# Filler matmuls taken out of the two routing stretches of a two-block kernel

## The chip, the cores and the metric

One core of a Trainium2 chip runs the whole program. The metric is the device time of one execution in microseconds (us), the lower the better.

## The reference, cut to what matters

A first block (attention, short convolution, two dense feed-forward layers) is followed by a second block of two layers. Each of those mixes the sequence, closes with a layer norm, and sends the 256 tokens through a mixture of 16 experts in 4 groups:

```
x = post_norm(x, mixed @ w_o[layer], ln_mix_g[layer], ln_mix_b[layer])
probs_g = softmax(xf @ w_group + b_group);        p_top, g_idx = top_k(probs_g, 1)
logits_e = (xf @ w_router + b_router).reshape(T, 4, 4)     # the chosen group's four
w_top, e_local = top_k(softmax(in_group), 2);     w_top = w_top / sum(w_top)
h = silu(einsum('td,edf->tef', xf, w_gate)) * einsum('td,edf->tef', xf, w_up)
y = einsum('tef,efd->td', h * gates[:, :, None], w_down)
```

All of it is float32; D is 1024, an expert is 256 wide.

## The kernel before

Every engine has its own instruction stream, written out by hand, with semaphores between them. The large products are done with each operand split into a high and a low part and three matmuls (`mm3`, L2436 to L2438). Weights stream in units of 1 MB; ScalarE (ACT, L735) makes the high part of a unit, VectorE (DVE, L1485) the low part, up to three units ahead of TensorE (PE).

An expert stage (`after_norm`, `router`, `moe` on PE) begins where the last product of the closing output projection ends. The order of PE in it is:

- eight small matmuls for the router's bias (L3027), then the transposes of the normed tokens (L3045), the first half of them after `scaled0`, the second after `x_ready` (DVE L2107). ACT copies the transposed rows out (`h_high`, L846), DVE makes the low parts (`h_low`, L1607) in four pieces, and each piece lets PE start two of eight steps of the router (L3064, L3065);
- the router's sums go to DVE (L2127) and come back to PE to be turned (L3073); PE then makes the slot numbers (L3088, L3089). DVE picks the best two of each group, and the last step of that (L2139) lets PE sum the uses of the experts (L3093). DVE (L2155 to L2166) derives the classes from the sums, PE counts the places (L3100 to L3105), DVE builds the selection matrices `sel_r` (L2178), and PE gathers the tokens of each group by matmuls with them (`gather`, L3122): 32 instructions, of which the first 16 release DVE (L2330) to scale the first gathered rows. ACT (L1282) and DVE (L2301) split these, and then `gate_up(0)` can begin.

The rest of `moe` runs 19 tiles of expert work (`gate_up`, `turn`, `down`), 36 large matmuls each.

In the waits of that order PE runs fillers: `keep_busy(count, bank)` multiplies `ones` by `ident` into an unused bank, at L2536.

```
for _ in range(count):
    pe.matmul(ps[:, bank, 0:P], ones[:, :], ident[:, :], start=True, stop=True)
```

Each is two instructions in the trace. There are 135 such fillers in the program. In the stretch between the end of the closing projection and the gathers there are 5, 3, 2, 1, 1, 1, 2, 14, 7 and 6 of them, in this order, 42 for each of the two expert stages.

Of the kernel before, what the change touches and what calls it, by code (L numbers as in the profile page):

```python
# [100 lines left out]
def build(nc, A, out):  # L101
    ctx = ExitStack()
    with ctx:
# [214 lines left out]
        def ln_cols(kind, layer):  # L318

            o = C_LN + 32 * kind + 8 * layer  # L320
            return cols[:, o:o + 8], cols[:, o + 16:o + 24]
# [2108 lines left out]
        def _(pe):  # L2430
# [3 lines left out]
            def mm3(o, h1, l1, h2, l2, start, stop):  # L2434

                pe.matmul(o, h1, h2, start=start, stop=False, skip_group_check=True)  # L2436
                pe.matmul(o, h1, l2, start=False, stop=False, skip_group_check=True)  # L2437
                return pe.matmul(o, l1, h2, start=False, stop=stop, skip_group_check=True)  # L2438
# [18 lines left out]
            def bank_of_h(fresh, k):  # L2457

                if fresh and k % 2 == 0:
                    pe.wait_ge(h_ready, hr.up())  # L2460
# [72 lines left out]
            def keep_busy(count, bank):  # L2533

                for _ in range(count):
                    pe.matmul(ps[:, bank, 0:P], ones[:, :], ident[:, :], start=True, stop=True)  # L2536
# [367 lines left out]
            def mem_block(q, b, pair):  # L2904

                if b == 0:
                    pe.wait_ge(l_split, lsp.up())
                u, tok = n[0] % SPL, slice((b - 2) * P, (b - 1) * P)
                for k in range(UK):
                    m_h, m_l, w_h, w_l = mem_h[:, UK * q + k, :], mem_l[:, UK * q + k, :], wh[u][:, k, :], wl[u][:, k, :]  # L2910
                    first, last = q == k == 0 and b % 2 == 0, q == 1 and k == UK - 1
                    if b < 2:
                        cs = slice(b * P, (b + 1) * P)
                        i = mm3(ps[:, pair, b * S:(b + 1) * S], w_h[:, cs], w_l[:, cs], m_h, m_l, first, last)
                    else:
                        i = mm3(ps[:, pair + 1, (b - 2) * S:(b - 1) * S], m_h[:, tok], m_l[:, tok], w_h[:, 256:512], w_l[:, 256:512], first, last)
                if b == 3:
                    i.then_inc(unit_used, 1)
                    used.up()
                    n[0] += 1  # L2920
                    lin[0] += q
# [100 lines left out]
            def after_norm(count, router_bias_of=None):  # L3022
                if router_bias_of is not None:
                    pe.wait_ge(row_loaded, (208, 336)[router_bias_of])
                    shift = ln_cols(0, router_bias_of)[1]
                    for k in range(KT):
                        i = pe.matmul(ps[0:20, 2, P:P + 1], rw[:, k, :], shift[:, k:k + 1], start=k == 0, stop=k == KT - 1,  # L3027
                                      skip_group_check=True)
                    i.then_inc(router_shift, 1)
                    keep_busy(5, 0)  # L3030
                else:
                    pe.wait_ge(mem_back, 32)
                    pe.wait_ge(lin_evac, evac.up())
                    for b in range(4):
                        mem_block(0, b, 0)
                for t in range(TT):
                    if t:
                        pe.wait_ge(x_ready, count)
                    else:
                        pe.wait_ge(scaled0, sc0.up())  # L3040
                        pe.wait_ge(x1_summed, sc0.value())
                    for g in (0, 2, 1, 3) if router_bias_of is None else range(4):
                        for k in range(2):
                            c = (2 * g + k) * P
                            i = pe.transpose(ps[:, 4 + g, k * S + t * P:k * S + (t + 1) * P], xs[:, t, c:c + P], ident[:, :])  # L3045
                        if t:
                            i.then_inc(xt_ready, 1)
                            xt.up()
                    if t == 0:
                        if router_bias_of is None:  # L3050
                            mem_block(1, 0, 0)
                        else:
                            keep_busy(3, 0)
                if router_bias_of is None:
                    for b in range(1, 4):
                        mem_block(1, b, 0)

            def router():

                keep_busy(2, 0)  # L3060
                pe.wait_ge(rw_low, rwlr.up())
                for k in range(KT):
                    bank_of_h(True, k)
                    pe.matmul(ps[0:40, 1, 0:S], rwr[:, k, :], hh[:, k, :], start=k == 0, stop=False, skip_group_check=True)  # L3064
                    i = pe.matmul(ps[0:20, 1, 0:S], rwh[:, k, :], hl[:, k, :], start=False, stop=k == KT - 1, skip_group_check=True)  # L3065
                    if k in (1, 3, 5):
                        keep_busy(1, 0)
                i.then_inc(router_sums, 1)
                rsum.up()
                keep_busy(2, 0)  # L3070
                pe.wait_ge(sums_out, rsum.value())
                for t in range(TT):
                    i = pe.transpose(ps[:, 3, 40 * t:40 * t + 40], router_out[:, t * P:(t + 1) * P], ident[0:40, 0:40])  # L3073
                i.then_inc(router_turned, 1)
# [7 lines left out]
            def moe():  # L3082
                first_tri, all_ones = mstrict[:, 0:P], ones[:, :]

                def sort_in():

                    pe.wait_ge(row_loaded, 208)
                    pe.matmul(ps[:, 2, 0:P], all_ones, first_tri, start=True, stop=False, skip_group_check=True)  # L3088
                    pe.matmul(ps[:, 2, 0:P], all_ones, ident[:, :], start=False, stop=True, skip_group_check=True)  # L3089
                    keep_busy(14, 0)  # L3090
                    pe.wait_ge(group_ready, grp.up())
                    for t in range(TT):
                        i = pe.matmul(ps[:, 3, 176:176 + NEXP], all_ones, uses[:, t, :], start=t == 0, stop=t == 1, skip_group_check=True)  # L3093
                    i.then_inc(use_sums, 1)
                    uss.up()
                    keep_busy(7, 0)
                    pe.wait_ge(class_ready, uss.value())
                    c0, c1 = classes[:, 0, :], classes[:, 1, :]
                    p0, p1 = ps[:, 3, 80:88], ps[:, 3, 88:96]
                    pe.matmul(p0, first_tri, c0, start=True, stop=False, skip_group_check=True)  # L3100
                    pe.matmul(p1, all_ones, c0, start=False, stop=False, skip_group_check=True)
                    pe.matmul(p1, first_tri, c1, start=False, stop=False, skip_group_check=True)
                    for o in (p0, p1):
                        pe.matmul(o[:, GRP:2 * GRP], all_ones, c0[:, 0:GRP], start=False, stop=False, skip_group_check=True)
                        i = pe.matmul(o[:, GRP:2 * GRP], all_ones, c1[:, 0:GRP], start=False, stop=o is p1, skip_group_check=True)  # L3105
                    i.then_inc(pos_ready, 1)
                    psr.up()
                    keep_busy(6, 0)
                    pe.wait_ge(sel_ready, sel.up(2))
                    pe.wait_ge(rows_high, rhi.up())  # L3110
                    for k0 in (0, UK):
                        for low in (False, True):
                            if low:
                                pe.wait_ge(rows_low, rlo.up())
                            for k in range(k0, k0 + UK):
                                gather(k, 0, low)

                def gather(k, w0, low):

                    part = rows_l[k // UK][:, k % UK] if low else rows_h[:, k]  # L3120
                    for t in range(TT):
                        i = pe.matmul(gather_bank(k), part[:, t, :], sel_r[t][:, w0 * P:(w0 + 2) * P],  # L3122
                                      start=not low and t == 0 and k % 2 == 0, stop=low and t == 1, skip_group_check=True)
                    if low and k % 2:
                        i.then_inc(gathered, 1)
                        gth.up()
# [123 lines left out]
                scatter(GRP)  # L3250

            after_norm(5, 0)
            router()
            moe()
            flip[0] = 0
# [120 lines left out]
```

## Time and profile before

| | |
|---|---|
| median of 3 runs | 1380.94 us (1378.62 to 1382.7) |
| profiled execution, its own time | 1378.74 us |
| its span, first to last instruction | 1377.1 us |
| PE busy | 1316.7 us, 96% of the span |
| DVE busy | 1033.0 us, 75% |
| ACT busy | 750.0 us, 54% |
| mean granted TensorE clock | 0.988 of full speed |

The engines overlap, so their shares don't add up. A filler counts as busy. The granted clock is 1.00 at 2.4 GHz and 0.50 at 1.2 GHz. A matmul record lasts longer than the distance to the next one, since matmuls are pipelined: the distance between starts is the rate, the duration tells when its result is there.

### The profile page before, as it was taken

To read this page: it belongs to the slowest core of one execution; us is meant where nothing else is said; L and a number is where in the kernel's file an instruction comes from. 1 tells how busy PE (TensorE), PEld (TensorE's weight loads), DVE (VectorE), ACT (ScalarE), POOL (GpSimd) and SP (SyncE) were. 2 spreads that over 40 slices of the span, in tenths; PEclk is the share of its full clock that TensorE was granted. 3 is DMA by queue.
4 is the path that set the end of the run, shared out by engine and by line. 5 is a ranking of instruction groups with operands and counts; after the bars stand their busy time and mean duration, and the time that the engine had idled before them with its cause. 6 is when DMAs were issued, how large, how long until landed. Compare 5 with 4: busy or idle time off the path is not lost.

```text
span 1377.1 us, 19426 instructions
## 1 busy us (share of the span) xinstructions
PE 1316.7 (96%) x7436; PEld 1130.2 (82%) x7436; DVE 1033.0 (75%) x1121; ACT 750.0 (54%) x772; POOL 79.2 (6%) x83
## 2 busy tenths in 40 slices
PE   4999999999999999999999999999999989999996
PEld 4988778888899778888999888878889968887884
DVE  7888878888777774544676767899896366789997
ACT  2665533333444544443383456867766565777773
POOL 0000000000000000000000010000111200000001
PEclk9999999999899999999999999999999999999998
DMA  9997589998685476557433344999995622699991
GB/s 357 387 322 242 181 268 309 309 308 273 214 275 184 147 252 209 182 187 244 154 126 119 123 139 136 318 320 351 349 370 189 190 70 66 203 317 318 352 336 62
DMA packets 204686, 325.63 MB, mean 236 GB/s; under 512 B 9328, under 2 KB 142128, under 8 KB 204096
## 3 DMA queue, kind: packets, MB, share of 16 engines
q1 hardware_dynamic: 191024, 272.52, 58.9%
q0 software_dynamic: 13584, 52.03, 11.1%
q8 instruction: 54, 0.88, 0.3%
q14 instruction: 24, 0.20, 0.0%
HBM read 321.36 MB, written 3.15 MB: 236 GB/s over the span
## 4 chain that ended last, share of the span: by engine, by line
PE 83%; DVE 9%; ACT 3%; DMA 2%; issue 1%; SPq 0%; POOL 0%; ACTq 0%; DVEq 0%; POOLq 0%
PE ps L2436 24%; PE ps L2438 23%; PE ps L2437 23%; DVE w_low L1485 3%; PE ps L2979 2%; ACT w_high L735 2%; PE ps L2536 1%; PE ps L2815 1%; PE ps L3122 1%; DMA mem_t_low<-mem_kept_low 1%; DMA raw<-in_w_qkv 1%; PE ps L2547 1%; PE ps L3226 1%; DVE h_low L2301 1%; PE ps L3170 1%
## 5 line engine op out<-in xcount | busy, mean ns | idle before, releaser
L1485 DVE TENSOR_TENSOR w_low<-raw,w_high 128x2048 fp32r<-128x2048 f32 (+1 forms) x248 | 575.9, 2327 | 216.8 <-ACT w_high L735 214.5
L735 ACT ACTIVATE w_high<-raw 128x2048 fp32r<-128x2048 f32 (+1 forms) x248 | 472.7, 1907 | 292.5 <-PE ps L2438 270.0
L2436 PE MATMUL ps<-w_high,h_high 128*128 128x512 f32 (+1 forms) x872 | 344.8, 395 | 8.7 <-DVE h_low L1625 4.5
L2438 PE MATMUL ps<-w_high,h_low 128*128 128x512 f32 (+1 forms) x872 | 337.8, 387 | 0.0
L2437 PE MATMUL ps<-w_low,h_high 128*128 128x512 f32 (+1 forms) x872 | 337.8, 387 | 0.0
L2436 PEld LDWEIGHTS ps<-w_high,h_high 128*128 128x128 f32 x872 | 164.6, 189 | 42.8 <-issue 7.2
L2438 PEld LDWEIGHTS ps<-w_high,h_low 128*128 128x128 f32 x872 | 164.7, 189 | 34.1
L2437 PEld LDWEIGHTS ps<-w_low,h_high 128*128 128x128 f32 x872 | 164.9, 189 | 31.1 <-issue 0.2
L2436 PE MATMUL ps<-h_high,w_high 128*128 128x256 f32 x592 | 172.0, 291 | 3.0 <-DVE h_low L1625 3.0
L2438 PE MATMUL ps<-h_high,w_low 128*128 128x256 f32 x592 | 168.1, 284 | 0.0
L2437 PE MATMUL ps<-h_low,w_high 128*128 128x256 f32 x592 | 168.1, 284 | 0.0
L2436 PE MATMUL ps<-w_high,act_high 128*128 128x512 f32 x336 | 133.9, 398 | 5.3 <-DVE act_low L2315 5.3
L2438 PE MATMUL ps<-w_high,act_low 128*128 128x512 f32 x336 | 131.0, 390 | 0.0
L2437 PE MATMUL ps<-w_low,act_high 128*128 128x512 f32 x336 | 130.9, 390 | 0.0
L2436 PEld LDWEIGHTS ps<-h_high,w_high 128*128 128x128 f32 x592 | 114.2, 193 | 6.2 <-issue 5.7
L2437 PEld LDWEIGHTS ps<-h_low,w_high 128*128 128x128 f32 x592 | 114.3, 193 | 1.0 <-issue 1.0
L2438 PEld LDWEIGHTS ps<-h_high,w_low 128*128 128x128 f32 x592 | 114.1, 193 | 0.0
L2436 PEld LDWEIGHTS ps<-w_high,act_high 128*128 128x128 f32 x336 | 63.1, 188 | 25.7 <-DVE act_low L2315 12.1
L2438 PEld LDWEIGHTS ps<-w_high,act_low 128*128 128x128 f32 x336 | 63.1, 188 | 13.5
L2437 PEld LDWEIGHTS ps<-w_low,act_high 128*128 128x128 f32 x336 | 63.1, 188 | 12.2
L1548 DVE SCALAR_TENSOR_TENSOR scratch<-scratch,silu_c 128x512 f32<-128x512 f32 x70 | 52.6, 752 | 3.7 <-DMA scratch<-in_w_ada 1.2
L1548 DVE SCALAR_TENSOR_TENSOR features<-scratch,silu_c,features 128x512 f32 (+1 forms) x70 | 52.6, 752 | 2.5
(419 smaller groups left out, 1422.8 us busy)
## 6 DMA issues: line engine op xcount, KB each, us to landing
raw<-in_w_down SPq DMA_DIRECT2D x120, 512.0 KB, 4.8
raw<-in_w_gate_up SPq DMA_DIRECT2D x88, 512.0 KB, 5.5
scratch<-in_w_ada POOLq DMA_DIRECT2D x40, 1024.0 KB, 5.6
raw<-in_w_gate SPq DMA_DIRECT2D x76, 512.0 KB, 5.0
raw<-in_w_up SPq DMA_DIRECT2D x76, 512.0 KB, 6.2
raw<-in_w_qkv SPq DMA_DIRECT2D x24, 512.0 KB, 16.4
raw<-in_w_o SPq DMA_DIRECT2D x24, 512.0 KB, 4.7
raw<-in_w_in SPq DMA_DIRECT2D x24, 512.0 KB, 5.6
```

The source lines that it names most:

```text
L735: act.activation(wh[u % SPL][:, :, 0:w], raw[u % RAW][:, :, 0:w], ACT.Copy).then_inc(h_split, 1)
L1485: dve.tensor_tensor(wl[u % SPL][:, :, 0:w], raw[u % RAW][:, :, 0:w], wh[u % SPL][:, :, 0:w].bitcast(F32), ALU.subtract).then_inc(l_split, 1)
L1548: i = dve.scalar_tensor_tensor(acc, w, s, acc, ALU.mult, ALU.add)
L2301: dve.tensor_tensor(window_h(hl, w)[:, ks, :], in_windows[:, w, ks, :], window_h(hh, w)[:, ks, :].bitcast(F32), ALU.subtract).then_inc(win ...
L2436: pe.matmul(o, h1, h2, start=start, stop=False, skip_group_check=True)
L2437: pe.matmul(o, h1, l2, start=False, stop=False, skip_group_check=True)
L2438: return pe.matmul(o, l1, h2, start=False, stop=stop, skip_group_check=True)
L2536: pe.matmul(ps[:, bank, 0:P], ones[:, :], ident[:, :], start=True, stop=True)
L2547: i = pe.matmul(ps[:, bank, 4 * c + q:4 * c + q + 1], acc_of(layer, 6 * which + c)[:, q * P:(q + 1) * P], ones[:, 0:1], start=True, stop=True)
L2815: i = pe.transpose(ps[:, 2, k * S + t * P:k * S + (t + 1) * P], Z[:, 512 + t * FW + k * P:512 + t * FW + (k + 1) * P], ident[:, :])
L2979: i = pe.matmul(ps[:, o + j // 2, c:c + P], kk[:, h, tok], (qd if l else q)[:, h, tok], start=True, stop=True)
L3122: i = pe.matmul(gather_bank(k), part[:, t, :], sel_r[t][:, w0 * P:(w0 + 2) * P], start=not low and t == 0 and k % 2 == 0, stop=low and t = ...
```

## The change

The fillers of that stretch are taken out, in both expert stages. Nothing takes their place, and no wait, bank or other instruction is altered. The fillers elsewhere in the program (51 of 135) stay, the eleven ahead of the last `down` of an expert stage among them.

```
                     i.then_inc(router_shift, 1)
-                    keep_busy(5, 0)
...
-                    if t == 0:
-                        if router_bias_of is None:
-                            mem_block(1, 0, 0)
-                        else:
-                            keep_busy(3, 0)
+                    if t == 0 and router_bias_of is None:
+                        mem_block(1, 0, 0)
...
             def router():
-                keep_busy(2, 0)
                 pe.wait_ge(rw_low, rwlr.up())
                 for k in range(KT):
...
-                    if k in (1, 3, 5):
-                        keep_busy(1, 0)
                 i.then_inc(router_sums, 1)
                 rsum.up()
-                keep_busy(2, 0)
                 pe.wait_ge(sums_out, rsum.value())
...
                     pe.matmul(ps[:, 2, 0:P], all_ones, ident[:, :], start=False, stop=True, skip_group_check=True)
-                    keep_busy(14, 0)
                     pe.wait_ge(group_ready, grp.up())
...
                     uss.up()
-                    keep_busy(7, 0)
                     pe.wait_ge(class_ready, uss.value())
...
                     psr.up()
-                    keep_busy(6, 0)
                     pe.wait_ge(sel_ready, sel.up(2))
```

## Rows read from the trace of the kernel before

**Rows 1.** The page: span, PE's busy time, granted clock in 40 slices.

```profile
span 1377.1 us, 19426 instructions
...
PE 1316.7 (96%) x7436; PEld 1130.2 (82%) x7436; DVE 1033.0 (75%) x1121; ACT 750.0 (54%) x772; POOL 79.2 (6%) x83
...
PEclk9999999999899999999999999999999999999998
```

**Rows 2.** The fillers' line, in each expert stage: ns min/median/max, first and last start.

```profile
L2536 PE MATMUL ps<-ident,ones x84: 270/275/377, 814.8 to 831.8; 128*128 128x128 f32 x84
...
L2536 PE MATMUL ps<-ident,ones x84: 270/275/377, 1152.6 to 1169.8; 128*128 128x128 f32 x84
```

**Rows 3.** Timeline of PE, first expert stage: start, us, work, [idle before].

```profile
816.93 0.83 PE L2536 MATMUL ps<-ident,ones 128*128 128x128 f32 x6
...
819.84 0.28 PE L3064 MATMUL ps<-h_high,router_parts 128*40 128x256 f32 x1 [0.56 <-DVE h_low L1607]
...
820.19 0.28 PE L3065 MATMUL ps<-h_low,router_parts 128*20 128x256 f32 x1
...
822.26 0.28 PE L3065 MATMUL ps<-h_low,router_parts 128*20 128x256 f32 x1
...
823.90 3.29 PE L2536 MATMUL ps<-ident,ones 128*128 128x128 f32 x28
827.03 0.52 PE L3093 MATMUL ps<-scratch,ones 128*128 128x16 f32 x4
827.40 1.81 PE L2536 MATMUL ps<-ident,ones 128*128 128x128 f32 x14
829.04 0.30 PE L3100 MATMUL ps<-scratch 128*128 128x8 f32 x2
...
830.53 1.58 PE L2536 MATMUL ps<-ident,ones 128*128 128x128 f32 x12
832.46 0.39 PE L3122 MATMUL ps<-act_high,rows_high_part 128*128 128x256 f32 x1 [0.35 <-DVE act_low L2178]
...
834.36 0.28 PE L3122 MATMUL ps<-act_low,rows_low_part 128*128 128x256 f32 x1
...
837.28 0.50 PE L2436 MATMUL ps<-w_high,h_high 128*128 128x512 f32 x1 [0.72 <-DVE h_low L2301]
```

**Rows 4.** Timeline of DVE, the same stretch.

```profile
816.87 0.82 DVE L2107 TENSOR_SCALAR x_rows<-x_rows,stats 128x1024 f32<-128x1024 f32 x1
...
819.00 2.48 DVE L1607 TENSOR_TENSOR h_low<-ps,h_high 128x512 fp32r<-128x512 f32 x4 [1.01 <-ACT h_high L846]
...
826.14 0.19 DVE L2139 TENSOR_TENSOR scratch<-scratch 128x32 f32<-128x32 f32 x1
...
828.72 0.17 DVE L2166 TENSOR_TENSOR scratch<-scratch 128x8 f32<-128x8 f32 x1
...
831.73 0.68 DVE L2178 TENSOR_TENSOR act_low<-ps,scratch 128x512 fp32r<-128x512 f32 x1
...
834.76 1.00 DVE L2330 TENSOR_SCALAR features<-ps,cols 128x256 f32<-128x256 f32 x2 [1.22 <-PE ps L3122]
```

**Rows 5.** Stretches of PE: length, busy (instructions), granted clock, DMA share, GB/s.

```profile
163.90:167.20 3.30, 3.30 (x9) 0.50 0.00 0
167.30:170.00 2.70, 2.70 (x13) 1.00 0.35 55
...
358.40:361.80 3.40, 3.40 (x18) 0.50 0.81 235
```

**Rows 6.** Timeline of PE ahead of two falls of the clock.

```profile
163.11 0.47 PE L2436 MATMUL ps<-w_high,h_high 128*128 128x512 f32 x1 [2.26 <-DVE h_low L1625]
...
355.64 4.30 PE L2547 MATMUL ps<-ones,features 128*128 128x1 f32 x32
359.80 3.65 PE L2523 MATMUL ps<-ident,rows 128*128 128x128 f32 x16
```

**Rows 7.** Timeline of PE in the first expert stage's later part.

```profile
906.33 0.50 PE L2436 MATMUL ps<-w_high,act_high 128*128 128x512 f32 x1 [1.95 <-DVE act_low L2315]
```

More of the change, by code:

```diff
@@ L3029, in after_norm @@
                     i.then_inc(router_shift, 1)
-                    keep_busy(5, 0)
                 else:
@@ L3048, in after_norm @@
                             xt.up()
[L3049 to L3053, printed above, removed]
+                    if t == 0 and router_bias_of is None:
+                        mem_block(1, 0, 0)
                 if router_bias_of is None:
@@ L3058, in router @@
             def router():
-                keep_busy(2, 0)
                 pe.wait_ge(rw_low, rwlr.up())
@@ L3065, in router @@
                     i = pe.matmul(ps[0:20, 1, 0:S], rwh[:, k, :], hl[:, k, :], start=False, stop=k == KT - 1, skip_group_check=True)
-                    if k in (1, 3, 5):
-                        keep_busy(1, 0)
                 i.then_inc(router_sums, 1)
                 rsum.up()
-                keep_busy(2, 0)
                 pe.wait_ge(sums_out, rsum.value())
@@ L3089, in sort_in @@
                     pe.matmul(ps[:, 2, 0:P], all_ones, ident[:, :], start=False, stop=True, skip_group_check=True)
-                    keep_busy(14, 0)
                     pe.wait_ge(group_ready, grp.up())
@@ L3095, in sort_in @@
                     uss.up()
-                    keep_busy(7, 0)
                     pe.wait_ge(class_ready, uss.value())
@@ L3107, in sort_in @@
                     psr.up()
-                    keep_busy(6, 0)
                     pe.wait_ge(sel_ready, sel.up(2))
```

## The prediction

> **What bounds the kernel now.** I read the page first. TensorE (PE) is busy for 96% of the span and its granted clock is at nine tenths or more in 39 of 40 slices [rows 1], so on the whole the kernel ends when PE ends, and PE runs at 2.4 GHz nearly throughout. But a filler counts as busy, so in the two stretches of the change this share says nothing. There I read the fillers' own line: 84 instructions, two per filler, in each stretch, spread over 17.0 and 17.2 us [rows 2]. Then came the timelines of PE and VectorE (DVE) side by side [rows 3, 4]. The reader is to see a hand-over from engine to engine: PE turns rows, DVE splits them, PE sums the router, DVE picks, PE sums, DVE sorts, PE counts, DVE builds the selection, PE gathers. Each waits for the one before it, so this chain is the path, and a microsecond in it is a microsecond at the end: nothing large can start on PE until `gate_up(0)` at 837.28 [rows 3]. Last I read the granted clock around every place where PE had been quiet [rows 5 to 7].
>
> **The change, first what it gives back.** A filler is worth something only where it ends after the wait that it fills.
> - The 5 and the 3 fillers around the first transposes: the second transposes need DVE's L2107, which ends at 816.87 + 0.82 = 817.69 [rows 4]; the 3 end at 816.93 + 0.83 = 817.76 [rows 3], within a hand-over of it. 0.
> - The 2 ahead of the router end before h_low is there: PE still waits 0.56 us before 819.84 [rows 3]. 0.
> - The three single ones inside the router: DVE delivers a piece every 2.48 / 4 = 0.62 [rows 4]. The first group of four matmuls starts at 819.84 and ends at 820.19 + 0.28 = 820.47, so it takes 0.63. The fourth could start three pieces later, at 821.70, and end at 822.33; it ends at 822.26 + 0.28 = 822.54 [rows 3]. Gain 0.21.
> - The 2 behind the router cover DVE's step L2127 and the way back. 0.
> - The 14: L3093 starts at 827.03 [rows 3], and DVE's L2139 ends at 826.14 + 0.19 = 826.33 [rows 4]. A hand-over from DVE to PE takes 0.05 (L2178 ends at 832.41, the gather starts at 832.46). Gain 827.03 - 826.38 = 0.65.
> - The 7: L3100 starts at 829.04, L2166 ends at 828.72 + 0.17 = 828.89 [rows 3, 4]. Less the hand-over, gain 0.10.
> - The 6: PE is idle for 0.35 us behind them before 832.46 [rows 3]. 0.
>
> Together 0.21 + 0.65 + 0.10 = 0.96 us per stage, 1.9 us for both (the second stage has the same pattern, as many records in the same time [rows 2]).
>
> **What it takes away.** Without fillers, PE has nothing of size between its slot numbers, done at about 823.6 (they end where the 14 begin), and the gathers near 832: 8 us with 4 + 14 instructions of 4 to 16 columns. What does the granted clock do then? Three rows:
> - The transposes end near 160.85, PE is idle for 2.26 us and starts again at 163.11 [rows 6]. At 163.9, 3.0 us after the quiet began, the clock is at 0.50, and it is back at 1.00 at 167.3, 4.2 us after the restart [rows 5].
> - From 355.64 on PE runs 32 matmuls of one column back to back, never idle [rows 6]. From 358.4 the clock is at 0.50 [rows 5], 2.8 us after they began: small instructions do not hold it.
> - Before 906.33 PE is idle for 1.95 us between large matmuls [rows 7], and the clock holds.
>
> So a quiet of 8 us with only small matmuls in it should bring the clock to 1.2 GHz, some 3 us after 823.6, thus about 826.5, where L3093 stands. I take this as the likeliest case. It then stays down until about 4 us behind the start of the gathers. The price, per stage:
> - L3093: 4 instructions take 827.40 - 827.03 = 0.37, 0.11 each at some distance [rows 3]. At half clock the distance is 0.213: sixteen transposes took 3.65 from the first start to the last end, 15 distances and one duration of about 0.42 [rows 6]. Four times 0.10, and about 0.1 for a later end, is 0.5 if all are slow, 0 if none is. I take 0.25.
> - L3100 to L3105: 14 instructions from 829.04 to 830.53, 0.106 each [rows 3]. 13 distances of 0.107 more, and 0.1 for the last one's longer duration: 1.5.
> - The first 16 gathers: the first starts at 832.46, the sixteenth at 834.36, 0.12 apart when the first one's delay is taken off [rows 3]. 15 x (0.213 - 0.120) = 1.4, and 0.14 for the last one's duration (0.42 against 0.28): 1.54. At half clock they last 3.4 us, less than the 4.2 us that the clock took to come back, so all sixteen pay. If it comes back after 2 us, only nine do, 0.85.
> - The other 16 gathers lie beside DVE's and ACT's work on the first rows: L2330 starts at 834.76 and `gate_up` at 837.28, 2.52 us [rows 3, 4]. With the clock back during them they need about 2.4. If that cover were gone, by a clock that stays down through them all, they would cost 0.6 more.
> - The transposes and the router lie before the fall; were the clock down in the router too, its groups of four would take 0.85 each where DVE delivers one every 0.6, 1.0 more.
>
> Loss 0.25 + 1.5 + 1.54 = 3.3; bounds 2.3 and 4.9. Net 3.3 - 0.96 = 2.3 us per stage, 4.6 us for the two. Nothing later gives it back: the weights for the stage are in place before it and their splits wait for PE's use of the units, so the whole expert stage moves with `gate_up(0)`. What is late next is that start, and with it every tile.
>
> On idle gaps the row above shows a fall with a gap of only 2.26 us. The Trainium skill, "TensorE: Matmul & The Clock Gate", section "Why this matters for your kernels", tells the reader to avoid gaps of more than about 3 us between bursts of matmuls. No single gap in the changed kernel would be that long (about 2.6, 1.4 and 1.8 us by the timelines), so by the rule the sum would be -1.9 and not +4.6. The row of 163.11 and the one-column row speak against it, and I go by them.
>
> **The rivals.**
> - *The clock holds.* The hand-overs do keep PE doing something every 2 us or so, and a gap of 1.95 us was harmless [rows 7]. Then only the 0.96 per stage counts: 1380.9 - 1.9 = 1379.0, not slower. It decides where the small matmuls count as work; the one-column row says that they don't. The rule of the Trainium skill named above would give this. Chance 0.08.
> - *The clock falls late or in one stage only.* If in one stage it falls only after L3105, or is back before the gathers are half done, that stage comes out near 0 to +0.8, and the sum near +2.5: 1383.4. Chance 0.15.
> - *A further fall in the expert stages.* The quiet of 1.95 us before 906.33 [rows 7] and its like in the second stage just hold the clock now, while 2.26 us did not [rows 6]. When everything before them moves by 2 to 4 us against whatever the clock goes by, one of them may tip. That is 3.4 us at half clock [rows 5], 1.7 us at most of PE's work, less what DVE's own pace would have cost anyway; I take 1.3. Sum +5.9: 1386.8. Chance 0.25.
> - *The change does nothing.* That would need gains and losses to cancel, with the fall only for L3093 and the counts: within the second case.
>
> **How the numbers follow.** The profiled execution took 1378.74 us, 1.64 around its span; with +4.6 it would be 1383.3. The median of the runs is 1380.94, 2.2 above it, so the number is given for the median: 1380.9 + 4.6 = 1385.5. My forecast, one fall in each stage and none beside, has 0.52, with its own range +3.0 to +6.0 from the bounds per stage. The low end of the range is the late fall with a repeat's spread, +0.8 (1381.7), the high end a further fall with the upper costs, +7.6 (1388.5); outside lie the case of a holding clock and little else. A measurement of this kernel tells 0.3% or 4.1 us from no change. Of the forecast's 0.52, some 0.32 lies above 4.1; of the further fall's 0.25, 0.23; of the rest 0.01. Slower 0.56; faster needs over 4.1 us where only 1.9 are to be had, 0.02; the same 0.42.
>
> **What would show it.** In the profile of the changed kernel: a granted clock of 0.50 from about 826 to about 837 and again about 1166 to 1178; L3100 to L3105 0.213 apart; sixteen gathers in about 3.5 us where they took 2.2; the last router matmul 0.2 earlier; L3093 at most 0.05 behind L2139; DVE's durations unchanged. I am wrong if the clock reads 1.00 there, if it falls already in the transposes, or if the expert stages behind shrink or grow by more than a microsecond.

## The result and the profile after

| kernel | median, us | lowest to highest | runs |
|---|---|---|---|
| before, same chip | 1380.39 | 1378.49 to 1382.70 | 5 |
| after | 1388.86 | 1386.41 to 1390.91 | 5 |

The ratio is 1.0063, with a 95% interval of 1.0045 to 1.0082: slower by 8.5 us, where the forecast was 4.6. The profiled execution of the changed kernel took 1386.41 us.

The page of the changed kernel:

```profile
span 1384.7 us, 19090 instructions
...
PE 1311.5 (95%) x7268; PEld 1122.8 (81%) x7268; DVE 1033.1 (75%) x1121; ACT 750.4 (54%) x772; POOL 79.1 (6%) x83
...
PEclk9999899999999999999999989999999998999998
```

168 matmuls are gone (7436 to 7268), but PE's busy time fell by only 5.2 us against [rows 1]. At about 0.11 us from one to the next (the 7 fillers are 14 such matmuls, and took 1.81 us [rows 3]) they had filled some 19 us; the rest has come back as longer matmuls: in the five stretches at 0.50 below PE is busy for 29.2 us, and at full rate the same matmuls would take about half of that. Of the 40 slices of the granted clock three read 8 ahead of the last: the fifth, the 24th with the first routing stretch and the 34th with the second. Before, only the eleventh did. DVE's 1033 us are unchanged.

Stretches of PE in the changed kernel (length, busy and instructions, granted clock, DMA share, GB/s):

```profile
819.90:823.30 3.40, 1.43 (x10) 1.00 0.00 0
823.40:837.00 13.60, 9.60 (x43) 0.50 0.00 0
837.10:840.00 2.90, 2.90 (x17) 1.00 0.00 0
1161.30:1164.60 3.30, 3.25 (x16) 0.50 0.00 0
1164.80:1168.00 3.20, 1.05 (x7) 1.00 0.00 0
1168.20:1181.70 13.50, 9.77 (x44) 0.50 0.01 1
...
905.30:908.60 3.30, 1.40 (x6) 1.00 0.20 38
908.80:912.10 3.30, 3.30 (x11) 0.50 0.96 347
1117.00:1120.30 3.30, 3.29 (x14) 0.50 0.00 0
```

The granted clock is at 0.50, which is 1.2 GHz, from 823.4 to 837.0 and from 1168.2 to 1181.7, where the forecast put it. It is at 0.50 at three more places: in the second stage's router (1161.3), and twice between the two openings (908.8 and 1117.0). In the profile of before the clock held at all five places.

Timeline of PE in the first expert stage of the changed kernel (start, duration, work, [idle before]); L3059 and L3060 are the former L3064 and L3065, L3084 is L3093, L3090 to L3095 are L3100 to L3105, and L3111 is L3122:

```profile
818.00 0.28 PE L3059 MATMUL ps<-h_high,router_parts 128*40 128x256 f32 x1 [1.00 <-DVE h_low L1607]
...
820.09 0.28 PE L3060 MATMUL ps<-h_low,router_parts 128*20 128x256 f32 x1
...
821.51 0.39 PE L3081 MATMUL ps<-ident,ones 128*128 128x128 f32 x2
824.22 1.03 PE L3084 MATMUL ps<-scratch,ones 128*128 128x16 f32 x4 [2.32 <-DVE scratch L2139]
826.65 0.60 PE L3090 MATMUL ps<-scratch 128*128 128x8 f32 x2 [1.40 <-DVE scratch L2166]
...
829.23 0.57 PE L3095 MATMUL ps<-scratch,ones 128*128 128x4 f32 x2
831.58 0.58 PE L3111 MATMUL ps<-act_high,rows_high_part 128*128 128x256 f32 x1 [1.79 <-DVE act_low L2178]
...
834.95 0.41 PE L3111 MATMUL ps<-act_low,rows_low_part 128*128 128x256 f32 x1
...
838.00 0.50 PE L2436 MATMUL ps<-w_high,h_high 128*128 128x512 f32 x1
```

And DVE beside it. L3084 starts 0.06 us behind the end of L2139 (823.97 + 0.19 = 824.16), as a full hand-over takes, and DVE's durations are those of [rows 4].

```profile
823.97 0.19 DVE L2139 TENSOR_TENSOR scratch<-scratch 128x32 f32<-128x32 f32 x1
...
835.48 0.99 DVE L2330 TENSOR_SCALAR features<-ps,cols 128x256 f32<-128x256 f32 x2 [2.82 <-PE ps L3111]
```

Each pair of starts below is one link of the chain, so the differences add up to what the stage lost. The second stage's own starts are in the next fence.

| from the start of ... to the start of ... | before | after, stage 1 | forecast | after, stage 2 |
|---|---|---|---|---|
| first router matmul, last one | 2.42 | 2.09 (-0.33) | -0.21 | 3.18 (+0.76) |
| last router matmul, L3084 | 4.77 | 4.13 (-0.64) | -0.65 | 4.21 |
| L3084, L3090 | 2.01 | 2.43 (+0.42) | +0.15 | 2.43 |
| L3090, first gather | 3.42 | 4.93 (+1.51) | +1.5 | 4.94 |
| first gather, `gate_up(0)` | 4.82 | 6.42 (+1.60) | +1.54 | 6.42 |

Before comes from [rows 3]; the second stage had the same to within 0.03. The ends of the two openings of before, which [rows 3] shows only in part, are:

```profile
814.35 0.56 PE L3027 MATMUL ps<-cols,scratch 128*20 128x1 f32 x16
...
1152.10 0.56 PE L3027 MATMUL ps<-cols,scratch 128*20 128x1 f32 x16
...
1175.23 0.50 PE L2436 MATMUL ps<-w_high,h_high 128*128 128x512 f32 x1 [0.72 <-DVE h_low L2301]
```

With the part ahead of the router (0.06 less in stage 1, 0.01 more in stage 2) the first stage's opening, from the first of the 16 one-column matmuls ahead of them to `gate_up(0)`, went from 22.93 to 25.43 us: +2.50 where the forecast had +2.3. The second went from 23.13 to 26.88: +3.75. The same timeline there:

```profile
1155.65 0.56 PE L3027 MATMUL ps<-cols,scratch 128*20 128x1 f32 x16
1156.93 1.09 PE L3044 MATMUL ps<-ident,x_rows 128*128 128x128 f32 x8 [0.73 <-ACT x_rows L774]
1159.25 1.09 PE L3044 MATMUL ps<-ident,x_rows 128*128 128x128 f32 x8 [1.23 <-DVE x_rows L2107]
1161.35 0.40 PE L3059 MATMUL ps<-h_high,router_parts 128*40 128x256 f32 x1 [1.00 <-DVE h_low L1607]
...
1164.53 0.36 PE L3060 MATMUL ps<-h_low,router_parts 128*20 128x256 f32 x1
...
1168.74 1.03 PE L3084 MATMUL ps<-scratch,ones 128*128 128x16 f32 x4 [2.32 <-DVE scratch L2139]
...
1176.11 0.58 PE L3111 MATMUL ps<-act_high,rows_high_part 128*128 128x256 f32 x1 [1.79 <-DVE act_low L2178]
...
1182.53 0.49 PE L2436 MATMUL ps<-w_high,h_high 128*128 128x512 f32 x1
```

The reader is to see the idle times of 0.73, 1.23 and 1.00 us between short bursts, and behind them router matmuls of 0.41 us, 0.21 apart: the clock is down here as well. It came back at 1164.7 and fell again at 1168.2. The router took 3.18 us where the first stage's took 2.09.

The rest of the two profiled spans: the part ahead of the first opening is 1.78 us shorter, the part between the two openings 2.83 longer (317.65 against 314.82 us; the falls at 908.8 and 1117.0 are in it), the part behind the second one 0.3 longer. With 2.50 and 3.75 that is the 7.6 us between the spans. The part ahead runs before any filler of the change is due, so its 1.78 us are chance; in the fourteen profiles it takes 811.1 to 815.3 us.

### The profile page after: what moved, and what is told of

Its sections match the earlier page's. It is cut to its first block, busy times and chain, and to the rows that moved or that the text cites. A ratio compares the mean times of both kernels' runs of the same rounds, so it can differ in the third digit from the quotient of the medians.

```text
span 1384.7 us, 19090 instructions
## 1 busy us (share of the span) xinstructions
PE 1311.5 (95%) x7268; PEld 1122.8 (81%) x7268; DVE 1033.1 (75%) x1121; ACT 750.4 (54%) x772; POOL 79.1 (6%) x83
## 3 DMA queue, kind: packets, MB, share of 16 engines
HBM read 321.36 MB, written 3.15 MB: 234 GB/s over the span
## 4 chain that ended last, share of the span: by engine, by line
PE 81%; DVE 10%; ACT 3%; DMA 2%; issue 1%; POOL 1%; SPq 0%; DVEq 0%; ACTq 0%; POOLq 0%
PE ps L2436 23%; PE ps L2438 22%; PE ps L2437 22%; DVE w_low L1485 3%; PE ps L2979 2%; PE ps L3111 2%; ACT w_high L735 2%; PE ps L2815 1%; DMA mem_t_low<-mem_kept_low 1%; DMA raw<-in_w_qkv 1%; PE ps L2547 1%; PE ps L3215 1%; DVE h_low L2301 1%; DMA scratch<-in_k_nones 1%; PE ps L3159 1%
## 5 line engine op out<-in xcount | busy, mean ns | idle before, releaser
L2438 PEld LDWEIGHTS ps<-w_high,act_low 128*128 128x128 f32 x336 | 63.3, 189 | 13.6
```

## The experiments

Two theories stood against each other. One: the forecast's mechanism with its prices, the late fillers (14, 7 and 6) alone carrying the loss, and the rest of the 8.5 us being falls at other places. The other: the early fillers (5, 3, 2, the single ones, 2), priced at nothing but a gain, carry a part. A third question was whether fillers of one column, as many in the same places, do the same as fillers of 128. Each "before" is the median of the runs of the kernel before that were made on the same chip with it.

| run | left out, or changed | median, us (runs) | before (runs) | ratio, 95% interval |
|---|---|---|---|---|
| e1_early_out | the early fillers, both stages | 1379.83 (12) | 1380.27 (26) | 1.000, 0.9984 to 1.0016 |
| e2_late_out | the 14, 7, 6 | 1385.44 (9) | 1380.27 (26) | 1.003, 1.0015 to 1.0045 |
| e3_one_column | the 14, 7, 6 of one column | 1389.81 (6) | 1380.27 (26) | 1.0065, 1.0043 to 1.0086 |
| e4_trim | single ones out, 14 to 11, 7 to 6 | 1377.79 (12) | 1380.27 (26) | 0.9981, 0.9968 to 0.9993 |
| e5_first_only | all, first stage only | 1383.66 (12) | 1379.16 (29) | 1.0031, 1.0015 to 1.0046 |
| e6_second_only | all, second stage only | 1382.65 (12) | 1379.16 (29) | 1.0029, 1.0014 to 1.0044 |
| e7_whole_again | the whole change | 1387.44 (6) | 1379.16 (29) | 1.0053, 1.0033 to 1.0073 |
| e8_fill_norms | e4 and 9 more behind each half's turn | 1377.40 (12) | 1379.16 (29) | 0.998, 0.9967 to 0.9994 |
| e9_14_out | only the 14 | 1384.15 (11) | 1380.12 (17) | 1.0036, 1.002 to 1.0053 |
| e10_7_6_out | only the 7 and the 6 | 1384.53 (7) | 1380.12 (17) | 1.0036, 1.0023 to 1.0049 |

### The early ones alone: e1_early_out

```diff
-                    keep_busy(5, 0)
...
-                            keep_busy(3, 0)
...
-                keep_busy(2, 0)
...
-                    if k in (1, 3, 5):
-                        keep_busy(1, 0)
...
-                keep_busy(2, 0)
```

> Only the seven early filler calls (5, 3, 2, three singles, 2) are taken out; the 14, 7 and 6 stay. In the changed kernel the clock fell once around the transposes of the second stage (1161.3, for 3.4 us), and that stage lost 3.75 us against 2.50 in the first. If the early fillers matter only through such a fall in some executions, the clock reads 1.00 from the router's end to gate_up in both stages and the time is -0.5 to +2.5 us, about +1. If instead the late quiet stretch alone set everything, it is the 0.2 us per stage that the singles give back: -0.4. If the early fillers carried half of the loss of 8.5, it is +4.

1379.83 against 1380.27: no difference, to within 2.2 us. The profile shows a fall nevertheless. Timeline of PE in the second stage of this kernel, then its stretches:

```profile
1155.67 1.97 PE L3044 MATMUL ps<-ident,x_rows 128*128 128x128 f32 x8 [1.23 <-DVE x_rows L2107]
```

```profile
1155.10:1161.90 6.80, 5.57 (x24) 0.50 0.01 2
1162.00:1176.30 14.30, 13.10 (x110) 1.00 0.00 0
```

The second transposes take 1.97 us instead of 1.09, and the opening 24.29 instead of 23.13. In the first stage of the same execution the clock held, and the opening took 22.88. So without the early fillers the clock can fall in the transposes and the router, and need not. The late fillers are kept here, and the clock is at 1.00 from 1162.0 on.

The twelve executions say the same as this one. Each has a mean granted clock on record; twice its shortfall from 1, times the span, is the time that the execution spent at half clock (in the profiles this comes 1 to 3 us under the sum of the stretches at 0.50). It is 38.6 us on average here and 33.1 for before on this chip, 5.5 more, with a 95% interval of 0.8 to 10.2. The fall costs time, and the single fillers that are gone give some back; in the sum nothing is left that could be measured.

### The late ones alone: e2_late_out

```diff
-                    keep_busy(14, 0)
...
-                    keep_busy(7, 0)
...
-                    keep_busy(6, 0)
```

> Only the 14, 7 and 6 are taken out; the early ones stay. By the theory that the clock falls in the quiet stretch between the slot numbers and the gathers, each stage loses 3.3 and gains 0.75, so +2.5 per stage and +5 us in all, with the clock at 0.50 for about 13.7 us in each stage. If the loss comes mostly from the early part, it is below +2.5. If the whole of +8.5 comes with it, something outside the two stretches pays as well.

+5.2 us by the medians, with an interval of 2.1 to 6.2; 2.6 per stage. The forecast's sum for this part is 3.3 - 0.65 - 0.10 = 2.55. Stretches of PE:

```profile
822.00:825.70 3.70, 1.95 (x15) 1.00 0.00 0
825.90:839.40 13.50, 9.81 (x44) 0.50 0.00 0
...
1170.70:1180.70 10.00, 7.30 (x33) 0.50 0.00 0
```

The router is at 1.00, then comes the fall that the forecast described. The openings take 25.76 and 25.62 us, 2.83 and 2.49 more than before: the forecast's prices hold where the early fillers are still there. The medians of this run and the one before it add up to +4.8, where the whole change costs +8.3 (e7) to +8.5: 3 us or more come only when both groups are gone, though each of these sums is uncertain by some 2 us.

### Fillers of one column: e3_one_column

```diff
+            def keep_thin(count, bank):
+                for _ in range(count):
+                    pe.matmul(ps[:, bank, 0:1], ones[:, :], ident[:, 0:1], start=True, stop=True)
...
-                    keep_busy(14, 0)
+                    keep_thin(14, 0)
...
-                    keep_busy(7, 0)
+                    keep_thin(7, 0)
...
-                    keep_busy(6, 0)
+                    keep_thin(6, 0)
```

> The 14, 7 and 6 are kept in number and place, but each multiplies one column instead of 128, so TensorE is as busy and as little idle as before and starts as many instructions. If small instructions don't hold the clock, it falls as in the changed kernel, nothing is gained back (the fillers take the same 0.11 us each, and 0.21 at half clock, so they also end later: the 14 by up to 2.9 us, of which some is hidden), and the time is +7 to +13 us. If what matters is that TensorE is not idle, the clock stays up and the time is that of before, 0.

Timeline and stretches of PE in the first stage:

```profile
822.97 4.29 PE L2541 MATMUL ps<-ident,ones 128*128 128x1 f32 x28
...
827.97 3.13 PE L2541 MATMUL ps<-ident,ones 128*128 128x1 f32 x14
```

```profile
821.50:824.70 3.20, 3.07 (x28) 1.00 0.00 0
824.90:841.80 16.90, 16.90 (x81) 0.50 0.00 1
```

PE is busy for 16.90 of 16.90 us, and the clock is at 0.50 through all of it. In the stretch ahead of the fall PE is busy for 3.07 of 3.20 us. The kernel is the slowest of the set (+9.5 us): 14 one-column matmuls at half clock take 3.13 us where 14 full ones took 1.81 [rows 3], so the thin ones no longer fit the waits that they stand in. So the fall needed no idle time, and a full busy share did not prevent it; fillers of 128 columns in the same places (in before and in e4) went with a clock of 1.00. This speaks against the rival of a holding clock. It also speaks against the rule of the Trainium skill that the forecast weighed ("TensorE: Matmul & The Clock Gate", section "Why this matters for your kernels", gaps of more than about 3 us): here the clock fell with no gap at all, and in the openings of the changed kernel, where it fell too, none is above 2.32 us.

### Fillers cut to their waits: e4_trim

```diff
-                    if k in (1, 3, 5):
-                        keep_busy(1, 0)
...
-                    keep_busy(14, 0)
+                    keep_busy(11, 0)
...
-                    keep_busy(7, 0)
+                    keep_busy(6, 0)
```

> Fillers are only cut to what the waits cover: the three singles in the router out, 14 cut to 11, 7 to 6, the rest kept. If the clock holds with that, each stage gains 0.2 + 0.65 + 0.1, so -1.5 to -1.9 us in all (1378.5 where before is 1380.4). If the singles or the three cut are needed to hold the clock, some executions show a fall in the stretch and the time is 0 to +2.5.

```profile
814.30:836.70 22.40, 20.54 (x175) 1.00 0.01 1
1151.80:1174.00 22.20, 20.26 (x176) 1.00 0.01 2
```

```profile
823.88 2.62 PE L2536 MATMUL ps<-ident,ones 128*128 128x128 f32 x22
826.37 0.62 PE L3091 MATMUL ps<-scratch,ones 128*128 128x16 f32 x4
```

The clock stays at 1.00 through both openings. L3091, the kernel's former L3093, starts at 826.37 where L2139 ends at 826.12 + 0.19 = 826.31: a hand-over behind it, so the wait is exactly covered. The openings take 22.39 and 22.25 us against 22.93 and 23.13, 1.4 us less, and the time is 2.5 us lower with an interval of 1.0 to 4.4 us. Counted from the first transposes they are 0.83 and 0.87 shorter, so 1.7 of the 1.9 us that the forecast counted as given back are to be had without the fall. The 0.10 per stage of the 7 fillers is not among them. This version is faster than both kernels, by 0.2% of before.

### One stage at a time: e5_first_only, e6_second_only, e7_whole_again

A flag lets all fillers pass in one stage only (shown is e5, with the second stage; e6 has `(1,)` in place of `(2,)`). e7 is the changed kernel once more, on the same chip.

```diff
+            def fill(count, bank):
+                if stage[0] in (2,):
+                    keep_busy(count, bank)
...
-                    keep_busy(14, 0)
+                    fill(14, 0)
```

> All 42 fillers of the first expert stage are taken out, those of the second stay. The forecast's own sum says +2.3 for one stage; the changed kernel's first stage measured +2.50 from the bias matmuls to gate_up. If each stage pays alone, the total is +2.5 to +3.5 over a mean of executions. If falls elsewhere belong to the change, it is +4 or more.

> All 42 fillers of the second expert stage are taken out, those of the first stay. +2.5 where only the late quiet stretch pays, +3.7 in executions with a fall in the transposes or the router as well. If the two stages add, this run and the one with the first stage only come to the +8.2 of the whole together; if they come to 5 or less, the whole was a chance of five executions or the stages act on each other.

> The changed kernel once more, on the chip and beside the executions of the others. By the stretches of its profile 6.25 of its +7.7 lie in the two expert stages' openings and the rest is falls elsewhere that before also has in some executions, which average out: +5.5 to +7. If the early fillers really cost nothing (their removal alone measured 0) and only the late ones count, +5. If the first measurement stands, +8.5.

+4.5 and +3.5 us; both together +8.3. The stages add up, within intervals of 2.1 to 6.3 and 1.9 to 6.1 us for the two, so there is no sign that one gives back or doubles what the other costs. Stretches of PE in e6, then in e7:

```profile
1157.70:1160.90 3.20, 3.20 (x16) 0.50 0.00 0
1164.50:1178.00 13.50, 9.93 (x45) 0.50 0.00 0
```

```profile
817.70:820.90 3.20, 2.83 (x14) 0.50 0.00 0
821.10:827.80 6.70, 2.85 (x21) 1.00 0.01 2
828.00:838.10 10.10, 8.08 (x37) 0.50 0.00 0
1165.90:1169.10 3.20, 2.79 (x14) 0.50 0.00 0
```

In e6 the router's fall comes in the second stage, in e7 in both. Two more profiles of the changed kernel were taken for this question:

> The changed kernel's profile once more, for where its clock falls. By the profiles so far each opening costs +2.5 where the clock falls once, in the late stretch, and +3.1 to +3.8 where it falls in the transposes or the router too (4 of 6 openings without fillers). One more profile gives two more openings in that range; an opening under +2.2 would speak against a fall in every execution.

> As the run before, a further profile: two openings between +2.5 and +3.8. The rest of the program should show falls behind the waits of about 2 us (near 160, 360, 470, 905, 1030, 1118, 1250) at varying ones of these places.

They took 1386.03 and 1388.95 us. All openings without fillers, split where the first transposes start (in before at 816.05 and 1153.81, L3045):

| execution | stage 1: ahead of the transposes | from there to `gate_up(0)` | stage 2: ahead | from there | its router |
|---|---|---|---|---|---|
| before | 1.70 | 21.23 | 1.71 | 21.42 | 2.42 |
| after | 1.61 | 23.82 | 1.28 | 25.60 | 3.18 |
| e5, e6 | 1.66 | 23.83 | 1.29 | 25.64 | 3.12 |
| e7 | 2.47 | 23.84 | 1.29 | 24.99 | 2.87 |
| e11 | 1.80 | 23.85 | 1.29 | 24.51 | 2.08 |
| e12 | 2.48 | 23.83 | 1.29 | 25.63 | 2.94 |

The split puts the loss in its place. In stage 1 it is +2.60 to +2.62 every time. It is so even in e7, where transposes and router were slow. That put L3084 0.43 us later than in the profile of after, but its matmuls ran at full rate in e7, and the 2.01 us from L3084 to the counts, 2.43 in after, gave it back. What varies ahead of the transposes is PE's wait for ACT's first normalized rows, and it does so with fillers too (1.70 to 3.13 over eight profiles, mean 1.96; without, 1.61 to 2.48, mean 2.00), so it isn't the change's. In stage 2 the whole opening is 2.67 longer in e11, whose router ran at full rate, and 3.15 to 3.80 in the four with a slow one. So the router's fall costs 0 in the first stage and up to 1.1 us in the second, and came there in four of five executions: 0.8 on average. The openings lose 2.6 and 3.4, 6.0 us in all.

The rest must lie between the openings or around them. From the first `gate_up(0)` to the second stage's one-column matmuls, with the places where the clock fell in that part:

| execution | us | against before | falls at |
|---|---|---|---|
| before | 314.82 | | none |
| e4 | 315.03 | +0.2 | none |
| e1 | 316.29 | +1.5 | 906 |
| e6 (first stage with fillers) | 316.30 | +1.5 | 905 |
| e8 | 317.00 | +2.2 | 905 |
| e11 | 315.39 | +0.6 | none |
| after | 317.65 | +2.8 | 909, 1117 |
| e12 | 317.42 | +2.6 | 911, 1120 |
| e5 (first stage without) | 317.45 | +2.6 | 907, 1116 |
| e7 | 320.13 | +5.3 | 910, 1033, 1121 |
| e2 (late ones out) | 317.16 | +2.3 | 1031 |
| e3 (one column) | 317.56 | +2.7 | 914, 1122 |
| e10 (7 and 6 out) | 316.91 | +2.1 | 1032 |
| e9 (14 out) | 320.19 | +5.4 | 906, 1029, 1117 |

The time follows the number of falls: 0 to 0.6 us without one, 1.5 to 2.3 with one, 2.6 to 2.8 with two, 5.3 and 5.4 with three. The five kernels with all of stage 1's late fillers (before, e4, e1, e6, e8) have 0.6 falls on average; the six profiles with none of them (e11, after, e12, e5, e7, e2) have 1.7. Their means, +1.1 and +2.7, differ by 1.6 us.

The recorded clocks of all executions do not bear that difference out. Their time at half clock, worked out as for e1, averages 32.5 us for before (72 executions) and 63.6 for the changed kernel (13): 31.0 more, with an interval of 28.4 to 33.6. The two openings (some 13.6 each) and the router (0.8 of a fall of 3.4) are some 30 of it, which leaves about 1 us: 0.3 of a fall for all the rest, hardly more than one by the interval. e2 and e5 have 22.2 and 14.0 us more than before on their chips, where the openings in their own profiles have 23.9 and 13.7. And e2's nine executions average 4.6 us above before, no more than the 5.3 of its two openings. So the falls between the openings may come more often in these profiles by chance.

### Both halves of the late fillers: e9_14_out, e10_7_6_out

```diff
-                    keep_busy(14, 0)
```

```diff
-                    keep_busy(7, 0)
-                    keep_busy(6, 0)
```

> Only the 14 are taken out. TensorE is then idle for 2.6 us ahead of the sum of uses and has 7 and 6 fillers behind it. If a gap like that with full fillers after it tips the clock in part of the executions (2.26 us did twice in before, 1.95 did not), the stage is 0.65 shorter where the clock holds and up to 2 longer where it falls: -1.3 to +3 in all, about +1. If only the sum of the three groups matters, it is near the +2.3 per stage of all three out.

> Only the 7 and the 6 are taken out, the 14 stay. The clock is then full until the sum of uses and quiet follows for 5 us, to the first gather. If what counts is the quiet just before the gathers, the clock falls in nearly every execution, between the counts and the gathers, and the first 16 gathers pay 1.5 and part of the counts up to 1.5: +1.5 to +3 per stage, +3 to +5 in all. If the clock needs the longer quiet of 8 us, it holds and the time is 0.

+4.0 and +4.4 us: leaving out either half costs nearly as much as leaving out both, which was +5.2. For e10 that is as expected; for e9 about +1 was expected and +3 at the most, so that expectation failed. Stretches of PE in e9:

```profile
819.00:835.10 16.10, 12.69 (x104) 1.00 0.00 0
1168.50:1171.70 3.20, 3.20 (x18) 0.50 0.00 0
```

and in e10:

```profile
826.50:834.00 7.50, 5.22 (x47) 1.00 0.00 0
834.20:840.80 6.60, 5.89 (x27) 0.50 0.00 0
1175.50:1182.10 6.60, 5.40 (x25) 0.50 0.00 0
```

In e9 the clock held in the first stage and fell for 3.3 us in the second, where the 7 fillers that follow at 1168.10 were run at half rate. In e10 the counts still run at full rate and only the gathers are slow.

In e9's profile the two openings take 22.53 and 24.21 us, only 0.7 more in sum than before. But the part between them took 320.19 us, 5.4 more, with falls at 905.6, 1028.5 and 1117.2: in that execution nearly the whole loss lay there. It is not typical of its kernel: it spent 38.7 us at half clock by its mean, the eleven executions 48.0 on average. Where the other ten lost their time no profile shows. In e10 the openings, counted from the first transposes, lose 1.78 and 1.62, and the part between them 2.1 (a fall at 1032.1).

### Fillers in other quiet places: e8_fill_norms

Besides the trim, nine fillers were put behind the turning of rows in each of three norms of the middle layers, once both halves are turned.

```diff
+                keep_busy(9, 0)
```

> The trimmed kernel with 9 fillers more behind each of the three plain norms' transposes, in the idle of 2.2 us ahead of the products (two of the falls of before lie behind such a gap). Each fall costs up to 1.7 us. If the fillers prevent them, the time is 0.5 to 2.5 us under that of the trimmed kernel (1375.5 to 1377.5). Where the clock is down already from the one-column matmuls ahead, nine fillers at half clock take 3.8 us, longer than the gap, and add up to 1.7: then it is no faster than the trimmed kernel or up to 2 slower.

```profile
464.00:478.00 14.00, 13.64 (x89) 1.00 0.05 18
```

The fall that before had at 471 us is gone; those at 158 and 359 us are not. 1377.40 against 1379.16 is a ratio of 0.998, the same as the trim's 0.9981. A gain in time beyond the trim isn't shown. The time at half clock did fall, by 5.0 us against before (interval 1.6 to 8.4), where with the trim alone it was 0.5 less (3.8 less to 2.8 more).

## Why the prediction was wrong in size and right in mechanism

- **The fall of the clock between the slot numbers and the gathers** was right. It came at 823.4 where about 826.5 was expected: 1.5 us behind the last slot-number matmul (821.51 + 0.39) and not 3, so ahead of L3084. (The forecast has those matmuls done at 823.6 in before, where the 14 begin; by [rows 3] these begin at 823.90.) The clock came back 5.4 us behind the start of the gathers where 4.2 was expected. The counts cost the forecast's 1.5 to within 0.01, the way from the first gather to `gate_up(0)` 1.60 for 1.54. Twenty-five of the 32 gathers were slow, not 16, and that cost next to nothing: DVE's and ACT's 2.52 us (835.48 to 838.00) lay beside the second sixteen, as the forecast argued. But the cover is used up: PE no longer waits the 0.72 us ahead of `gate_up(0)` [rows 3].
- **L3093** was mis-sized: all four of its matmuls were slow, so the upper bound of 0.5 applied and not 0.25.
- **The gains** were right: 0.33 for the single ones (forecast 0.21), 0.64 for the 14 (0.65). e4_trim shows them by themselves. The 0.10 for the 7 is not seen there.
- **The holding clock**, the one case on the other side, didn't occur in any of the ten openings.
- **"One fall in each stage and none beside"** is the step that failed, at two places. First the router: the forecast said that the transposes and the router "lie before the fall" and priced them at 0, with 1.0 as a bound. It followed the clock only from the place where the longest quiet begins, and took the early fillers for what they cover in time, which is nothing. With the 5, 3 and 2 in place the clock held in every profile between short bursts that, without them, have 0.73, 1.23 and 1.00 us of idle time between them. In the second stage this cost 1.1 us in the profile of after and 0.8 on average. The forecast had a price for it: the bound of 4.9 per stage is 0.25 + 1.5 + 1.54 with the 0.6 for the other gathers and the router's 1.0, and two stages of it, less the 0.96 each, come to +7.9. But the range of its main case ends at +6.0, and no rival has this fall. Then the falls behind the openings: the rival of a further fall, with a chance of 0.25 and a price of 1.3 for one. In the profile of after there were two (2.83 us with what else that part gained or lost), in three of the changed kernel's four profiles two or three, and on average 1.6 us more than in the kernels with the first stage's late fillers. Two of the forecast's own signs of being wrong were seen here: a fall already around the transposes (e7), and a part between the openings that grew by more than a microsecond.

The sum over the executions: thirteen of the changed kernel average 1387.88 us and 77 of before 1379.94, 7.9 apart, with an interval of 6.9 to 9.0. So 0.6 of the 8.5 by the first medians was the chance of five executions. The forecast's 4.6, 0.25 more per stage for L3093 and 0.8 for the router make 5.9, and the openings measured 6.0. The first two terms come out much the same in every profile; the router's is a count over five. With the 0.3 behind the second opening that is 6.3. The 1.6 that is left agrees with what the profiles have between the openings, but the recorded clocks leave only about 0.3 of a fall for it, some 0.5 us at the 1.5 or so that one costs, so its cause is open. The range's upper end, +7.6, held one further fall; the router's fall beside it had been left out.

What stays open is why the clock falls at 906, 1030 and 1118 us, 70 to 300 us behind the stretch that was changed. The work there is the same, and e9, whose first opening was shorter than before's, had all three falls, while e11, whose opening was 2.7 us longer, had none. That those falls come more often because of the change is a count over eleven profiles (three falls in five against ten in six); no run shows it that holds all else fixed, and the recorded clocks speak against it. Nor is it known why the router's fall comes in the second stage in four of five executions and in the first in one of five.

## What to carry to other kernels

Read what filler matmuls do from the granted clock of each stretch, not from PE's busy share: price the work of the stretch at either level, for every place where bursts are short, the first as well as the longest. Follow each group's end against the end of the wait that it fills: a group that outlasts it costs its overhang, and cutting it to that point (e4, ratio 0.9981) is the gain that removing it (1.0063) gives away. A filler that covers no time may still carry the clock, and half of them may be worth little without the other half (the 14 alone, or the 7 and 6 alone, kept 0.8 to 1.2 us of 5.2).

## What the runs showed of the hardware that was not expected

- A TensorE that was busy for 16.90 of 16.90 us with matmuls of 1 to 16 columns, and then with gathers, ran at 0.50 (e3).
- The same kernel's clock fell at some places in one execution and not in another. The changed kernel's router was at 0.50 in the second stage of the profile of after, in both stages of e7's, and in neither of e11's. 77 executions of before spread from 1375.9 to 1386.7 us, 0.8%, and the time at half clock of 72 of them from 19 to 44 us.
- Matmuls of 1 to 16 columns with 128 columns of weights are as far apart at half clock as the router's and the gathers' matmuls of 256 columns, 0.21 us, against 0.11 to 0.12 at full clock: the distance of small ones nearly doubles too.
